# Up-projection units of a convolutional feed-forward layer: the coming weights are split before the bank is evicted instead of after

### What is the reference?

```python
def conv_ffn(h, w_up, conv_w, conv_b, w_down):       # h: 256 x 1024
    u = h @ w_up                                     # 1024 x 5632 (2 * D_FF_2, D_FF_2 = 2816)
    u = depthwise_conv_over_tokens(u, conv_w, 3 taps) + conv_b
    g, up = jnp.split(u, 2, axis=-1)
    return (jax.nn.silu(g) * up) @ w_down

x = x + conv_ffn(rmsnorm(x, ffn_norm[l]), w_up[l], conv_w[l], conv_b[l], w_down[l])
```

### What does the change do?

In a conv unit that is not the last up unit of its layer, ScalarE calls `high_parts` right after the bank is full and before it writes the middle taps; before, it did so after them. VectorE calls `low_parts` before it waits for the middle taps; before, it did so after both outer taps. No instruction is added, taken away or resized, and no wait changes.

```diff
@@ ScalarE, conv unit
                     filled(act, x.u)
                     exp_set = False
                     o = conv_out(x)
+                    if not last_hidden(pos):
+                        high_parts(x)
                     if x.conv >= 4:
                         act.wait_ge(hid_ready, conv_hid[x.conv - 4] + 1)
...
                             ins.then_inc(mid_ready, 1)
-                    if not last_hidden(pos):
-                        high_parts(x)
                     if not x.up:
                         consumed(act, x.u)
@@ VectorE, conv unit
                     o = conv_out(x)
-
+                    if not last_hidden(pos):
+                        low_parts(dve, V, x, 0)
                     dve.wait_ge(mid_ready, x.conv + 1)
...
                             ins.then_inc(drained, 1)
-                    if not last_hidden(pos):
-                        low_parts(dve, V, x, 0)
                     if x.up:
```

### What does the profiler show before the change?

How to read it: one execution, slowest core, us unless ns; L and a number is a source line. 1 busy time by engine, 2 the same in 40 slices (tenths; PEclk the granted TensorE clock), 3 DMA queues, 4 the chain that set the end, 5 groups by cost and what they waited for, 6 DMA issues and landing times.

```text
span 1805.2 us, 30854 instructions
## 1 busy us (share of the span) xinstructions
PE 1692.3 (94%) x12092; PEld 1494.7 (83%) x12092; DVE 1042.1 (58%) x1972; ACT 833.3 (46%) x1546; POOL 81.6 (5%) x90
## 2 busy tenths in 40 slices
PE   3999989999999989997799999988999998989998
PEld 1985566888888879974799999868999998689998
DVE  4436644634343454358565566665877647668675
ACT  3327744523232342236344455574545546745443
POOL 2100001000000012110000001000000000000000
PEclk8999999999999999999999999999999999999999
DMA  8717763333333333347256663613666536046662
GB/s 250 212 47 254 238 175 104 108 104 94 94 101 98 94 117 94 113 135 220 82 152 180 178 181 106 182 35 106 182 182 190 149 110 179 21 139 176 180 191 86
DMA packets 406255, 254.48 MB, mean 141 GB/s; under 512 B 8448, under 2 KB 405024, under 8 KB 406112
## 3 DMA queue, kind: packets, MB, share of 16 engines
q1 hardware_dynamic: 404576, 248.80, 46.9%
q0 software_dynamic: 1536, 3.71, 0.8%
HBM read 251.36 MB, written 1.11 MB: 140 GB/s over the span
## 4 chain that ended last, share of the span: by engine, by line
PE 88%; DVE 6%; ACT 3%; issue 2%; DMA 1%; SPq 0%; DVEq 0%; ACTq 0%
PE bank L2151 72%; PE bank L2361 3%; PE bank L2372 2%; PE bank L2274 2%; PE bank L2382 2%; PE bank L2130 2%; PE bank L2162 1%; DVE parts L1118 1%; PE bank L2356 1%; DMA H<-ctx_t 1%; PE bank L2388 1%; ACT parts L1301 1%; PE bank L2397 1%; PE bank L2307 1%; ACT PR L1493 0%
## 5 line engine op out<-in xcount | busy, mean ns | idle before, releaser
L2151 PE MATMUL bank<-AT,parts 128*128 128x256 f32 (+1 forms) x4704 | 683.1, 308 | 14.7 <-DVE AT L1104 7.5
L2151 PEld LDWEIGHTS bank<-AT,parts 128*128 128x128 f32 x4704 | 639.2, 193 | 56.9 <-issue 18.2
L1301 ACT ACTIVATE parts<-raw 128x1024 fp32r<-128x1024 f32 (+1 forms) x368 | 368.7, 1041 | 333.4 <-PE bank L2151 323.2
L1118 DVE TENSOR_TENSOR parts<-raw,parts 128x1024 fp32r<-128x1024 f32 (+1 forms) x368 | 435.0, 1214 | 149.5 <-ACT parts L1301 149.1
L2151 PE MATMUL bank<-HID,parts 128*128 128x256 f32 (+1 forms) x2592 | 401.4, 317 | 9.1 <-DVE HID L1800 9.1
L2151 PEld LDWEIGHTS bank<-HID,parts 128*128 128x128 f32 x2592 | 368.2, 193 | 40.4 <-DVE HID L1800 9.7
L2151 PE MATMUL bank<-parts,AT 128*128 128x256 f32 x2112 | 269.3, 291 | 12.7 <-DVE WORK L1943 7.1
L2151 PEld LDWEIGHTS bank<-parts,AT 128*128 128x128 f32 x2112 | 265.6, 199 | 15.2 <-DVE WORK L1943 7.6
L2031 DVE SCALAR_TENSOR_TENSOR H<-bank,MOD,H 128x256 f32<-128x256 f32 x120 | 52.6, 480 | 158.7 <-PE bank L2151 158.7
L1301 ACT ACTIVATE TOK<-bank 128x512 f32<-128x512 f32 (+2 forms) x160 | 71.2, 487 | 148.7 <-PE bank L2151 119.9
L2016 DVE TENSOR_TENSOR PR<-PR 128x512 f32<-128x512 f32 x48 | 33.2, 691 | 113.8 <-ACT PR L1545 113.8
(11 more groups left out here) (200 smaller groups left out, 1258.9 us busy)
## 6 DMA issues: line engine op xcount, KB each, us to landing
raw<-mlp_w SPq DMA_DIRECT2D x128, 512.0 KB, 4.2
raw<-ada_w SPq DMA_DIRECT2D x96, 512.0 KB, 4.8
raw<-w_up SPq DMA_DIRECT2D x88, 512.0 KB, 4.7
raw<-w_in SPq DMA_DIRECT2D x32, 512.0 KB, 4.7
raw<-w_down SPq DMA_DIRECT2D x32, 512.0 KB, 4.3
raw<-odd_w_in SPq DMA_DIRECT2D x24, 512.0 KB, 4.1
raw<-w_out SPq DMA_DIRECT2D x16, 512.0 KB, 5.0
raw<-even_w_in SPq DMA_DIRECT2D x12, 512.0 KB, 10.1
```

The source lines that it names most:

```text
L1118: ng.tensor_tensor(chunk_part(c, 1), chunk_raw(c), chunk_part(c, 0).bitcast(F32), ALU.subtract)\
L1301: return nc.scalar.activation(o, i, ACT.Copy)
L2151: ins = MM(out, stay, move, start=opens and kt == 0 and i == 0, stop=kt == kts - 1 and i == 2 and stops)
```

### How long did it take before?

| | before |
|---|---|
| median of the runs | 1799.64 us |
| profiled execution, its time | 1807.0 us |
| its span | 1805.2 us |
| TensorE matmul busy | 1692.3 us (94%) |
| VectorE busy | 1042.1 us (58%) |
| ScalarE busy | 833.3 us (46%) |
| mean granted TensorE clock | 0.974 |
| chain that ended last, TensorE's share | 88% |
| ScalarE tanh of a gate unit (line 1621) | 633 ns |
| ScalarE rounded copy of `HID` in the feed-forward (line 1301) | 618 ns |
| TensorE busy from 1300 to 1350 us | 50.00 of 50.00 us |

### What was predicted before the run?

The prediction took TensorE to set the pace, filling a bank every 5.76 us while ScalarE and VectorE wait. From 1799.6 us it subtracted 1.5 us of start waits, giving about 1798.2 us, range 1795 to 1802.

### Did it help?

Run time stayed within half a per cent, up by 0.28%.

The change made the kernel a little slower: 1806.0 us median (1803.07 to 1809.09, 18 runs) against 1800.22 us (1798.38 to 1805.8, 18 runs), a ratio of 1.0028 with a 95% interval of 1.002 to 1.0036, or about 5.0 us. The range of 1795 to 1802 us did not hold it.

What follows compares the result with a forecast made beforehand.

Steps and rivals of the forecast that it cites:

- The wait of 0.7 us at the start of each layer should vanish, minus 1.5 us: Start of both feed-forward layers: TensorE's wait of about 0.7 us for split weights goes, saving 1.5 us in all.
- have some 3 us of slack: Conv units: ScalarE's and VectorE's weight-splitting work has some 3 us to spare, one reason a slower kernel was held unlikely.
- Later evictions cost nothing while seven banks rotate: Steady stretch: evictions delayed by 2.00 us of copies and 2.35 us of subtraction add no time.
- Gate and up units pass work back and forth, 11.8 us against 11.52: Gate-up pairs: hand-overs could add 0.5 us each, 11 us over 22 pairs, about 1811 us; held unlikely, slower overall 0.07.
- The last waits, 8.5 us, stay: Two waits for the last hidden values, 8.5 us together, remain because the last up unit keeps its order.

### Why was the prediction wrong?

The forecast was 1798.2 us, 1.5 us less than before; measured were 1806.0 us against 1800.22, about 5.0 us more by the ratio. The main cause lies where the up-projection hands over to the down-projection: with the split ahead of the eviction, hidden values and split weights come too late there, and TensorE takes 122.94 us from its first down-projection matmul to the one behind the layer's last wait, where it took 121.07. The wait at the start of the layer, now gone, gives back 0.89 us of these 1.87; about 1.0 us a layer is left, 2.0 us in all. The rest is the granted clock: behind the layers, in code that the change does not touch, TensorE ran at the lower of its two clocks, 1.2 GHz, for longer; eight matmuls added to each layer in the old order brought the same (1804.68 us). The mean granted clock averaged 0.9760 over 18 executions with the change and 0.9777 over 35 without it, and among the latter 0.001 went with about 1.5 us (1799.5 us at 0.979, 1806.9 us at 0.974): an estimate of 2.6 us. Both together are 4.6 us, the difference of the averages over all executions (1801.4 and 1806.0 us). Executions of equal clock bear out the first part roughly: at 0.975, 0.976 and 0.977 those with the change took 2.2, 0.6 and 3.7 us more (18 executions against 15).

- "The wait of 0.7 us at the start of each layer should vanish, minus 1.5 us": this step failed. The wait did go from that place, which saved 0.89 us a layer there, but it was moved. With only the first gate unit of each layer reordered, TensorE waited 0.82 us one unit later and the time stayed at 1800.91 us; with all but the last pair ahead of the down-projection reordered, it waited 0.64 us at the first down-projection unit and the kernel took 1800.27 us. Waits for split weights from 1236 us on summed to 1.5 us before, 1.3 to 1.6 us in these variants and 1.8 us with the full change. With the full change the waits of the down-projection, above all 0.55 us for the third unit's weights, stand in its place. This reads as a debt of ScalarE and VectorE, which keep TensorE's pace with little to spare; the runs show that the wait moved, not why it kept its size.
- "The parts", the split weights, "have some 3 us of slack": wrong where it counted. That figure was read in the steady up-projection, where indeed no wait came. At the passage to the down-projection the subtraction for the third unit ended 10.96 us after TensorE began the first unit and was due at 11.52 us: 0.56 us of slack. The change made it end at 12.47 us, and TensorE, already 0.40 us late from a wait for the hidden values, idled 0.55 us.
- "Later evictions cost nothing while seven banks rotate": this step failed too, and it is the one that turned the sign. Priced at nothing, they cost 1.87 us a layer from the first down-projection matmul on. It looked at the banks alone. The later evictions of a gate unit held back tanh (ScalarE idle 3.0 us in front of it) and the copy of `HID` behind it, and the up unit's split behind both, by 1.2 to 1.3 us in the trace. Tanh waits for outer taps that now stand behind the subtraction on VectorE, and ScalarE works through its instructions in order; so the delay passes from one unit to the next. The Trainium skill, in TensorE: Matmul & The Clock Gate, table at the head, calls the queues of ScalarE and VectorE strictly first in, first out; the trace agrees, with the split starting at 1302.91 right behind the tanh and copy that began at 1301.86. Reordering only the up units cost nothing (1801.2 us, ratio 0.9999, 0.9986 to 1.0012); reordering only the gate units made the kernel slower by a ratio of 1.004 (1.0028 to 1.0052). There the largest waits (0.82 and 0.84 us) stood at the fourth up-projection unit, so what is shown is that the order in the gate units costs, not that each wait comes by this path.
- "Gate and up units pass work back and forth, 11.8 us against 11.52", the strongest way to slower, at 11 us in all: the loop was named rightly and priced wrongly. The pace of a pair stayed at 11.52 us in the trace; the loop showed as a lag that is paid at the passage to the down-projection, in pieces of 0.14 to 0.55 us. Idle time grew by only 0.18 us in the first layer; three more interruptions, each with 0.16 us of restart, made it 0.66 us, and small losses behind the waits made it 1.0 us.
- "The last waits, 8.5 us, stay": nearly. Each fell from 4.3 to 3.87 us, with 0.14 or 0.15 us of a new wait just before.
- The clock was left out of the sum, and it is a part of about the same size. With the old order and only eight matmuls added to each layer (0.96 us a layer, 1.92 us in all), the kernel took 1804.68 us (ratio 1.0018, 1.0006 to 1.003), and its mean granted clock was 0.975 to 0.977 in all 12 executions, as in all 18 with the change and in 11 of 35 without either. In the traces, one execution each, layers of 181.3 to 181.7 us were followed by stretches of 170.1 to 170.4 and 20.8 us, and layers of 182.3 us and more by 172.5 to 172.8 and 21.4 to 22.0 us, whether the layer was longer by waits, by added matmuls or, in the kernel before, by half clock at its start. TensorE's idle time at the end of a layer was about the same, 3.87 and 4.28 us against 4.28, so its length does not tell them apart; what differs in these rows is its moment, later after the layer's start. Whether the moment alone decides, and why, no run shows. The Trainium skill, in TensorE: Matmul & The Clock Gate, Part 1, says that what watches TensorE's activity is free-running and does not reset when a kernel starts, and that one kernel varies from run to run. The runs agree that it varies: the kernel before had 0.978 or 0.979 in 24 of 35 executions and 0.974 to 0.977 in the other 11; that free running is the reason, none of them shows.

Between the trace of the change and that of a kernel with the waits of before, the layers and the stretches behind them add up to 5.5 us, but the spans differ by only 3.8 us, because the change's was 1.7 us ahead before the first layer, in code that is the same. That is the play of the clock between single executions, so the size of 5.5 us is partly luck; the medians differ by 5.8 us and the ratio says 5.0 (3.6 to 6.5). What stays open is how large a delay must be before the clock answers. A larger one did not get it back: with the gate units alone the layers were 2 to 3 us longer, and the stretches behind them took 172.83 and 22.0 us.

### What carries over to other kernels?

Before work is moved ahead of an eviction, follow what the eviction releases on the same in-order engine, and read the slack at the passage to the next stage, not in the steady stretch. A short wait at the start of a stage where two helper engines barely keep up may be a debt: taking it away there only moved it here. And when a change shifts TensorE by a microsecond or two, compare the granted clock as well, over many executions and in the stretches behind it: one kernel has long and short executions, so single traces mislead. A delay alone is the control that tells the clock's share apart.

### What did the runs show of the hardware that was not expected?

A delay of 1.92 us in two layers, made of plain matmuls with no new wait, took away the short executions: the mean granted clock was 0.975 to 0.977 in 12 of 12, where 24 of 35 had 0.978 or 0.979 without it. In its trace, stretches with unchanged code took 3.7 us more than in a kernel at 0.979 (2.57 and 1.12 us), with a granted clock of 0.88 instead of 0.94 over the 25 us behind the first layer's last wait and of 0.91 instead of 1.00 over 20 us later on. In seven traces, layers up to 181.7 us went with the shorter stretches and layers from 182.3 us with the longer ones, whatever had made the layer longer. A wait of TensorE cost its idle time, 0.16 us of restart and up to 0.10 us right behind it.
